# The place of the transpositions in TensorE's order, in two pipelined attentions

**Trace summary.** One profiled execution on the slowest core, in us unless ns is written; L12 is line 12 of the kernel. 1 busy time (PEld: TensorE's weight loads), 2 busy tenths in 40 slices (PEclk: granted clock), 3 DMA queues, 4 the chain that ended last, 5 costly groups with the idle time before them and its releaser, 6 DMA issues.

```text
span 2320.3 us, 28334 instructions
## 1 busy us (share of the span) xinstructions
PE 2062.5 (89%) x9850; PEld 1324.3 (57%) x9850; DVE 1591.6 (69%) x3655; ACT 1109.4 (48%) x2691; POOL 658.0 (28%) x624
## 2 busy tenths in 40 slices
PE   7889999999999988987778989997998999878886
PEld 6779998779999986532223434443444444333322
DVE  5846678756777879666667476656749656676654
ACT  5445534455543345454445364534537444445543
POOL 0000011100011007544443244344334334444441
PEclk9899999999999999999999999999999999999999
DMA  6225596823688648999999999999999999999997
GB/s 236 92 64 189 193 340 227 286 92 110 223 283 309 229 150 334 409 422 421 422 421 410 421 405 422 405 421 421 422 421 401 421 421 421 422 421 402 421 422 291
DMA packets 131349, 768.17 MB, mean 331 GB/s; under 512 B 14481, under 2 KB 16273, under 8 KB 59281
## 3 DMA queue, kind: packets, MB, share of 16 engines
q0 software_dynamic: 87552, 587.24, 61.9%
q1 hardware_dynamic: 42944, 177.75, 21.7%
q10 hardware_dynamic: 720, 1.51, 0.2%
HBM read 765.39 MB, written 1.05 MB: 330 GB/s over the span
## 4 chain that ended last, share of the span: by engine, by line
PE 53%; DMA 29%; DVE 10%; ACT 4%; issue 2%; POOL 1%; SPq 0%; ACTq 0%; DVEq 0%; POOLq 0%
DMA arena<-experts,arena 28%; PE bank L1013 14%; PE bank L564 9%; PE bank L566 9%; PE bank L565 9%; PE bank L1048 6%; DVE arena L2446 3%; PE bank L729 1%; POOL arena L530 1%; PE bank L703 1%; ACT arena L1572 1%; ACT arena L1571 1%; DVE arena L1937 1%; PE bank L593 0%; ACT arena L1567 0%
## 5 line engine op out<-in xcount | busy, mean ns | idle before, releaser
L1013 PE MATMUL bank<-arena 128*128 128x512 f32 x2048 | 980.5, 617 | 169.7 <-ACT arena L1572 169.2
L2446 DVE CUSTOM_DVE_ANT_0 arena<-arena 128x1024 f32<-128x1024 f32 x512 | 632.9, 1238 | 458.8 <-DMA arena<-experts,arena 458.0
L530 POOL DMA_INDIRECT arena<-experts,arena x512 | 573.8, 1121 | 817.9 <-PE bank L1013 770.5
L1013 PEld LDWEIGHTS bank<-arena 128*128 128x128 f32 x2048 | 373.7, 194 | 728.6 <-ACT arena L1572 373.3
L1567 ACT ACTIVATE arena<-arena 128x1 f32<-128x1 f32 x512 | 103.4, 202 | 587.1 <-DVE arena L2446 585.2
L1276 ACT CAST whi<-wring 128x1024 fp32r<-128x1024 f32 x228 | 238.1, 1049 | 252.1 <-PE bank L566 244.7
L1832 DVE TENSOR_TENSOR wlo<-wring,whi 128x1024 fp32r<-128x1024 f32 x216 | 263.3, 1223 | 114.6 <-ACT whi L1276 113.8
L1572 ACT ACTIVATE arena<-tab,arena 128x128 f32<-128x128 f32 x512 | 205.5, 401 | 16.7
L516 POOL DMA_DIRECT2D arena<-ada_w x64 | 34.0, 532 | 624.8 <-DVE adaM L1879 606.7
L564 PE MATMUL bank<-hTh,whi 128*128 128x256 f32 (+2 forms) x584 | 173.8, 298 | 15.9 <-DVE hTl L1841 9.5
L566 PE MATMUL bank<-hTh,wlo 128*128 128x256 f32 (+2 forms) x584 | 168.4, 288 | 0.0
(11 more groups left out here) (347 smaller groups left out, 2971.5 us busy)
## 6 DMA issues: line engine op xcount, KB each, us to landing
wring<-w_stream SPq DMA_DIRECT2D x236, 512.0 KB, 4.3
wring<-w_stream SPq DMA_DIRECT2D x48, 1024.0 KB, 9.0
arena<-ada_w POOLq DMA_DIRECT2D x64, 512.0 KB, 5.3
alibi<-ada_w POOLq DMA_DIRECT2D x32, 512.0 KB, 5.5
arena<-experts,arena POOLq DMA_INDIRECT x512, 15.0
xT<-xT_in SPq DMA_DIRECT2D x1, 1088.0 KB, 5.1
alibi<-alibi_in ACTq DMA_DIRECT2D x1, 1024.0 KB, 4.9
tab<-tab_in SPq DMA_DIRECT2D x1, 775.0 KB, 6.4
```

Source lines behind the costliest of these rows:

```text
L530: pool.indirect_dma_start(g_ring[:, r], None, experts[n // (2 * PEER_HEADS)], bass.IndirectOffsetOnAxis(idx[:, s // SLOTS % 2, s % SLOTS:s ...
L1013: last = mm(banks[2 * t + b][:, :], diag[:, r], g_ring[:, r, D + b * TILE_N:D + (b + 1) * TILE_N], start=s % SLOTS == 0, stop=s % SLOTS == ...
L2446: v.tensor_tensor_reduce(g_ring[:, r, 0:D], g_ring[:, r, 0:D], hrow[:, t], 1.0, 0.0, ALU.mult, ALU.add, act8[:, r:r + 1]).then_inc(dot_don ...
```

**Old kernel.**

- time, median of 3: 2319.24 us (2318.74 to 2321.4)
- profiled execution: its time, its span: 2322.11 us, 2320.3 us
- granted clock of TensorE, mean: 0.975
- TensorE busy: 2062.5 us, 89% of the span
- VectorE busy: 1591.6 us, 69%
- ScalarE busy: 1109.4 us, 48%
- the first attention: from about 97 to 142 us of the span
- the second attention: from about 486 to 527 us of the span

**Task.**

```python
# layer 0: 16 query heads of 64, 4 key heads
s = jnp.einsum('qgrd,qkgd->qgrk', q_blk, k_sel) * scale
s = jnp.where(valid[:, None, None, :], s, -jnp.inf)
p = jax.nn.softmax(s, axis=-1)
o = jnp.einsum('qgrk,qkgd->qgrd', p, v_sel)
...
# layer 1: 16 heads of 64
s = jnp.einsum('bhqd,bshd->bhqs', q[:, q0:q1], k[:, :q1]) * scale
s = jnp.where(causal, s + decay, -jnp.inf)
p = jax.nn.softmax(s, axis=-1)
o = jnp.einsum('bhqs,bshd->bqhd', p, v[:, :q1])
```

**Change tried.** In the loop over the steps of both attentions, in TensorE's program, the transpositions of quad n-2 are listed ahead of the scores of quad n. The values stay last. No instruction, wait or buffer is added or taken away, and the programs of the other engines are the same.

```diff
                 for n in range(N + 3):
+                    if 2 <= n < N + 2:
+                        turn(n - 2)
                     if n < N:
                         scores(n)
                     if layer == 0 and n == 0:
                         meta_turn()
                     elif layer == 0 and n == 1:
                         meta_values()
-                    if 2 <= n < N + 2:
-                        turn(n - 2)
                     if n >= 3:
                         copied(n - 3)
```

**Forecast.** The prediction took the kernel, where the change acts, to be bound by a loop through all engines, not by one of them. It summed 2319.2 + 12.4 (second attention) + 11.5 (first) to about 2343 us, range 2334 to 2351.

**After the run.** The kernel now needs 1.5% more time.

| | before | after |
|---|---|---|
| time, median | 2320.19 us (2318.74 to 2321.4) | 2355.93 us (2354.92 to 2356.93) |
| profiled span | 2320.3 us | 2353.1 us |
| granted clock of TensorE, mean | 0.975 | 0.965 |
| TensorE, VectorE, ScalarE busy | 2062.5, 1591.6, 1109.4 us | 2073.0, 1591.5, 1109.5 us |

The kernel became slower by 35.7 us, a ratio of 1.0154 with a 95% interval of 1.0142 to 1.0167. VectorE and ScalarE do the same work in the same busy time; TensorE, with the same 9850 instructions, is busy 10.5 us longer.

What follows compares the result with a forecast made beforehand.

Steps and rivals of the forecast that it cites:

- the loop: Both attentions: next scores wait for ScalarE's copies and the rest of the transpositions; 2.5 to 3.0 us more per second-attention step.
- in the shadow of the masking: Second attention, before the change: the transpositions, 1.47 us at 520.22, run during the masking and cost nothing.
- steps of 6.08 us: Second attention: four steps grow by 3.9, 2.5, 3.0 and 3.0 us, 12.4 us in all.
- The first term: Second attention, first of the four slower steps: about 3.9 us more, because the two steps before it already slip.
- a loop of 7 to 7.5 us: First attention: exponentials, copies, rest of transpositions, scores and masking take this, against 3.3 to 6.1; 11.5 us more in all.
- VectorE's rounds of selecting keys hide the first steps of the first attention: First attention: the selection rounds hide only the first steps; no separate size given.
- the 1.5 us that the prediction gives for both attentions: Both attentions: masking starts within 1.5 us of the scores, the reason given for doubting a faster kernel.
- Nothing is given back behind the attentions: Behind both attentions: the work there is serial, so none of the 12.4 and 11.5 us is recovered.
- The strongest way to the other side: Both attentions: transpositions begun sooner remove TensorE's waits for copies and low parts, some 10 us, for 2309 us; chance of faster 0.03.
- the 23.9 us of the forecast: Both attentions: the forecast loss, 12.4 us in the second and 11.5 us in the first.

**Why the direction and the loop were right, and the time was not.**

The main cause of the loss is a wait that the scores inherited. (A quad is four heads for one block of queries, the unit that passes from engine to engine.) TensorE works its program in order, and with the transpositions listed ahead of the next scores, the scores wait until ScalarE has copied the transpositions of the quad before out of their banks, and ScalarE starts these copies only behind its exponentials and, in the second attention, behind the cast of the values. With ScalarE's copies moved ahead of its exponentials, and TensorE's order as changed, the kernel took 2332.6 us against 2355.9: 23.3 us of the 35.7 were gone. With the old order and only the waits moved ahead of the scores it took 2339.6 us, 18.8 over before. These 18.8 us and the 11.8 us that stay with the copies ahead make 30.6 and not 35.7: TensorE's clock is low in other stretches in each of these kernels (0.66, 0.76 and 0.66 from 95 to 145 us with the waits alone, with the copies ahead and in the change), and how the rest divides is not shown.

Point by point:

- *The transpositions ran in the shadow of the masking and cost nothing; in front of the scores they and their wait lie on the loop.* Right. The idle time ahead of the transpositions that ended with ScalarE's copies rose in the first attention from 6.2 to 19.1 us, and the scores came behind it.
- *Second attention: steps of 6.08 us become 2.5 us longer with two key tiles and 3.0 us with three, the first one 3.9 us, 12.4 us in all.* The loop was right and was priced at full clock. It was forecast to last 8.6 and 9.1 us. With TensorE kept busy in its waits by added matmuls, the steps lasted 8.68, 9.12 and 9.12 us, and the stretch of the second attention grew by 11.2 us. In the change itself they lasted 10.01, 11.54 and 9.19 us and the stretch grew by 16.4 us: the values took 3.30 us instead of 1.96, the transpositions 2.79 instead of 1.5, the last values of the loop 4.51 instead of 2.83. The first term was too large: counted from the first scores of the attention, those of the fifth quad came 2.1 us later than before, and 0.8 us later with the waits filled. One reason is in the kernel before, where the clock was 0.80 from 485 to 490 us, among these first steps. So it is partly luck that the sum of 12.4 us came near 11.2: in these 11.2 us the last values of the loop still ran at half clock, for 1.6 us more.
- *First attention: a loop of 7 to 7.5 us instead of 3.3 to 6.1, and 11.5 us in all.* The loop of 7.20 to 7.53 us is there when the waits are filled; without that it was 7.82, 9.54 and 8.12 us, and the stretch grew by 19.2 us.
- *VectorE's rounds of selecting keys hide the first steps of the first attention.* Wrong. In the kernel before, masking started 3.80 us behind the start of the fourth quad's scores and 3.36 us behind the fifth's (not within the 1.5 us that the prediction gives for both attentions), and that was the room. But the loop through the copies ran from the second quad's transpositions on, with 4.04 us of waiting ahead of these and of the third quad's, 7.25 us apart. The fourth quad's scores came 5.9 us late and the fifth's 7.8 us (at 121.6 instead of 113.9), and VectorE, through with its two rounds, stood idle 3.12 and 2.79 us for them. TensorE's clock was 0.50 from 105 to 115 us, against 0.68 and 0.66 before. What that adds is not shown: the first two quads' transpositions took 1.97 and 1.94 us in both kernels, and only the third's more after (1.94 against 1.07). Even with the waits filled the first attention stayed 15.4 us longer, not 11.5.
- *Nothing is given back behind the attentions.* Right, as far as the runs can tell: the differences of the two stretches, 19.2 and 16.4 us, make up the 35.7, and the 2.2 us by which the part behind was shorter lie within its scatter over the traces.
- *The strongest way to the other side, transpositions begun sooner that take TensorE's waits away.* It did not come: TensorE's waits grew, in the second attention too, where those of the values for VectorE's low parts went from 5.4 to 10.2 us.

The step that failed is the sum, in two terms. The larger is the clock: every TensorE term in the sum, 0.7 us for the rest of the transpositions, 1.2 for the scores, 1.96 for the values, was taken from rows at full clock, while the change itself puts idle time into each step. In the changed kernel TensorE's idle times of 2.31 us ahead of the values and 1.5 us ahead of the transpositions follow each other in every step of the loop, and the granted clock fell to a mean of 0.66 from 525 to 530 us and 0.59 from 535 to 540, where before it was 1.00 from 490 us on. The matmuls that then ran at half clock were on the loop, so their stretch was added to the time. The runs price this at about 9.2 us: 2346.7 us with the waits filled against 2355.9, and the clock still fell in some steps of that kernel. Added to the 23.9 us of the forecast it gives 2352 us. The smaller term is the early steps of the first attention, taken as hidden: with the waits filled that attention was 3.9 us longer than forecast, and the second 1.2 us shorter.

The Trainium skill, in "TensorE: Matmul & The Clock Gate", section "HAM oscillation — how this bites in real kernels", describes a kernel in which the waits between short bursts of matmuls throw the clock back to half each time around. The traces here agree in kind: the granted clock from 485 to 545 us is 0.91 with the waits and 1.00 with the waits filled. They differ in two ways. The waits of that kernel are for DMA, of about 3 to 5 us each, while here none in the second attention's loop was longer than 2.31 us; and here the clock fell in some steps and not in every one, as the values at 546.84 us ran at full clock behind the same waits.

**What to carry to other kernels.**

In a software pipeline on in-order engines, list first on each engine what others wait for most, and ahead of a swap write down every semaphore that the piece moved forward waits for: those waits now stand ahead of all that follows it, and if one of them is served by an engine that itself stands behind the piece moved back, a loop has been closed. A swap on one engine may need its partner on another: here ScalarE's copies moved with TensorE's transpositions took back two thirds of the loss. And where a change puts idle time into TensorE's steps, price its matmuls on the path at both clock levels and let the range reach the slower sum.

**What the runs showed of the hardware.**

- The clock fell in steps in which TensorE's longest idle time was 2.31 us, and stayed up when these times were filled. Ahead of the last values of the changed kernel's second attention TensorE idled 1.54 us and 2.30 us with 3.3 us of work between, and these values (twelve records) took 4.51 us against 2.83 at full clock. A step earlier the same idle times stood ahead of the values at 546.84 us, and these took 1.96 us, at full clock.
- Added work made the changed kernel faster: 50 matmuls into banks that are overwritten took it from 2355.9 to 2346.7 us, while with 76 of them it took 2350.1 us. That last difference is not clear of noise (ratios of 1.0096 to 1.013 and 1.0111 to 1.0145 over the kernel before).
- A float32 matmul of 128x256 with float32 operands shows as two records, and eight of them took 3.62 us at full clock, 0.45 us each.
